# Value pages of the sample attention issued by GpSimd instead of SyncE

## The diff under test

The loop over value pages moves, with its waits, from SyncE's program to a new function that GpSimd runs after it has built the queries. SyncE keeps keys, the memory's keys and the prompt's values, and issues a sample's four key groups without values in between. Buffers, semaphores and what TensorE waits for stay as they are.

```diff
-    EARLY_PAGES = 10
...
             if b:
                 sp.wait_ge(used5, use_of[("msc", b - 1)] + 1)
                 sp.dma_start(mks[:, :, :], I["cache_mem_k"][0][b]).then_inc(mk_in, 16)
-                sp.wait_ge(used5, use_of[("pv", b - 1)] + 1)
-                sp.wait_ge(used5, use_of[("mpv", b - 1)] + 1)
-            else:
-                after_heads(sp, "products_done")
-            for v in range(UP):
-                if v == EARLY_PAGES:
-                    keys_of(b, GROUPS - 1, pages)
...
-                sp.dma_start(v_ring[:, v, :], src).then_inc(v_in[v // 8], 16)
...
+            keys_of(b, GROUPS - 1, pages)
             if b == 0:
                 after_heads(sp, "mem_stored")
                 sp.dma_start(mks[:, :, :], I["cache_mem_k"][0][b]).then_inc(mk_in, 16)
+
+    def value_pages(pool):
+        pool.wait_ge(table_in, 16)
+        for b in range(DEC_B):
+            if b:
+                pool.wait_ge(used5, use_of[("pv", b - 1)] + 1)
+                pool.wait_ge(used5, use_of[("mpv", b - 1)] + 1)
+            else:
+                after_heads(pool, "products_done")
+            for v in range(UP):
+                if v < PAGES:
+                    src = I["cache_v"][0][bass.ds(page(pool, b, v), 1)].rearrange("a p h d -> p (a h d)")
+                else:
+                    src = I["cache_mem_v"][0][b].rearrange("(t p) h d -> t p (h d)", p=P)[v - PAGES]
+                pool.dma_start(v_ring[:, v, :], src).then_inc(v_in[v // 8], 16)
+                if v == 0:
+                    if b == 0:
+                        after_heads(pool, "even_rows_stored")
+                        after_heads(pool, "odd_rows_stored")
+                    pool.dma_start(vn[:, :], O["new_v_sample"][0][b].rearrange("t h d -> t (h d)")
+                                   ).then_inc(vn_in, 16)
 
     def on_pool(pool):
...
                              qmT[:, h, SEQ:NT].rearrange("p (b t) -> p b t", b=DEC_B)).then_inc(built, 1)
+        value_pages(pool)
```

## The computation

```python
def dsa_sample(q, k, v, qi, wi, kidx, cache_k, cache_v, cache_kidx, page_table):
    # B = 8 samples, T = 8 tokens, 16 pages of 128 past keys each, 8 heads of 64
    ...
    sc = jnp.where(causal[None], indexer_scores(qi, wi, kidx_all), -jnp.inf)
    _, idx = lax.top_k(sc, topk)
    ...
    k_sel = jnp.where(is_new, k[bidx, nidx], cache_k[phys, off])
    v_sel = jnp.where(is_new, v[bidx, nidx], cache_v[phys, off])
    return sparse_core(q, k_sel, v_sel, valid)

def mem_attend(qm, mk, mv):          # 4 heads of 128, 256 memory tokens per sample
    s = jnp.einsum("bthd,bmhd->bthm", qm, mk) * (DH_MEM ** -0.5)
    p = jax.nn.softmax(s, axis=-1)
    return jnp.einsum("bthm,bmhd->bthd", p, mv)
```

## Baseline

| Quantity | Before |
|---|---|
| median of 3 runs | 3012.39 us |
| the profiled execution's own time | 3014.49 us |
| its span in the trace | 3012.8 us |
| mean granted TensorE clock | 0.984 |
| TensorE busy | 2876.1 us (95%) |
| VectorE busy | 2349.3 us (78%) |
| ScalarE busy | 1238.0 us (41%) |
| GpSimd busy | 1177.3 us (39%) |
| bytes on SyncE's queue (q1) | 330.41 MB |
| bytes on GpSimd's queue (q0) | 4.20 MB |

### Profiler output for the unedited kernel

The page is one execution under the profiler, slowest core; times in us unless marked ns, Lnnn a source line. Parts: engine busy times, 40 slices in busy tenths (PEclk is TensorE's granted clock), DMA queues, the critical chain, the costliest instruction groups (busy, mean ns, idle before and its releaser), DMA issues. The chain is left out here.

```text
span 3012.8 us, 56764 instructions
## 1 busy us (share of the span) xinstructions
PE 2876.1 (95%) x21204; PEld 2724.2 (90%) x21204; DVE 2349.3 (78%) x3880; ACT 1238.0 (41%) x2380; POOL 1177.3 (39%) x823
## 2 busy tenths in 40 slices
PE   6999989999999999999988999989999999899999
PEld 6999989999899999999875777689889999899999
DVE  8888897777749999999964666547478888977776
ACT  5444444444433333234434555522344444434443
POOL 4555545545443331223235000021355555445452
PEclk8999999999999999999998999989999999999999
DMA  5333322332322222222246677634533333233331
GB/s 158 92 92 100 97 81 88 92 92 85 116 57 86 86 86 73 84 71 67 63 148 221 239 252 241 240 104 136 153 97 101 100 95 94 79 92 108 100 93 60
DMA packets 359407, 340.35 MB, mean 113 GB/s; under 512 B 16831, under 2 KB 293666, under 8 KB 359134
## 3 DMA queue, kind: packets, MB, share of 16 engines
q1 hardware_dynamic: 354430, 330.41, 35.3%
q0 software_dynamic: 4128, 4.20, 0.5%
q10 hardware_dynamic: 576, 2.10, 0.2%
HBM read 299.60 MB, written 37.05 MB: 112 GB/s over the span
## 5 line engine op out<-in xcount | busy, mean ns | idle before, releaser
L294 PE MATMUL bank<-op_r_ffn,w_hi 128*128 128x256 f32 (+1 forms) x2992 | 581.6, 292 | 30.9 <-DVE op_r_ffn L275 15.7
L294 PEld LDWEIGHTS bank<-op_r_ffn,w_hi 128*128 128x128 f32 x2992 | 476.5, 191 | 37.7 <-issue 35.1
L294 PE MATMUL bank<-op_r_ffn,w_lo 128*128 128x256 f32 (+1 forms) x1496 | 433.8, 290 | 0.0
L294 PE MATMUL bank<-h_hi,w_hi 128*128 128x362 f32 (+1 forms) x1272 | 422.3, 332 | 6.8 <-ACT qi L2023 2.6
L435 POOL TENSOR_TENSOR w_lo<-sums_ffn,w_hi 128x512 fp32r<-128x512 f32 x214 | 317.5, 1492 | 263.1 <-ACT w_hi L431 263.1
L294 PE MATMUL bank<-h_lo,w_hi 128*128 128x362 f32 (+1 forms) x1272 | 418.8, 329 | 0.0
L294 PE MATMUL bank<-h_hi,w_lo 128*128 128x362 f32 (+1 forms) x1272 | 418.4, 329 | 0.0
L294 PE MATMUL bank<-op_r_ffn,more_hi_ffn 128*128 128x288 f32 (+1 forms) x1936 | 376.4, 292 | 15.0 <-ACT s_ffn L575 5.3
L294 PEld LDWEIGHTS bank<-op_r_ffn,more_hi_ffn 128*128 128x128 f32 x1936 | 307.9, 191 | 18.7 <-issue 9.4
L435 POOL TENSOR_TENSOR more_lo_ffn<-sums_ffn,more_hi_ffn 128x512 fp32r<-128x512 f32 x138 | 207.0, 1507 | 227.3 <-ACT more_hi_ffn L431 227.3
L294 PEld LDWEIGHTS bank<-op_r_ffn,w_lo 128*128 128x128 f32 x1496 | 286.9, 192 | 0.0
(11 more groups left out here) (425 smaller groups left out, 7225.3 us busy)
## 6 DMA issues: line engine op xcount, KB each, us to landing
raw<-in_w_ffn_in SPq DMA_DIRECT2D x132, 512.0 KB, 3.9
raw_ffn<-in_w_ffn_out SPq DMA_DIRECT2D x88, 512.0 KB, 3.5
v_ring<-in_cache_v SPq DMA_DIRECT2D x128, 256.0 KB, 4.5
raw<-in_w_in SPq DMA_DIRECT2D x53, 512.0 KB, 5.0
raw_ffn<-in_w_ffn_in SPq DMA_DIRECT2D x44, 512.0 KB, 3.8
kt_two<-in_cache_k SPq DMA_DIRECT2D x88, 256.0 KB, 3.6
kept_g<-stage SPq DMA_DIRECT2D x24, 544.0 KB, 3.1
gate<-kept_g SPq DMA_DIRECT2D x24, 544.0 KB, 3.6
```

Of the source, the lines that this page charges most:

```text
L294: mm = pe.matmul(out, left, right, start=(start and i == 0 and j == 0), stop=(stop and i == n - 1 and j == 2))
```

## On the chip

The kernel now needs 0.58% more time.

The kernel became slower: 3033.14 us, the median of 5 runs (3025.24 to 3038.41), against 3012.73 us before, the median of 5 (3010.69 to 3015.02). The ratio is 1.0058 with a 95% interval of 1.0047 to 1.0068, and the medians lie 20.4 us apart. The profiled execution took 3038.41 us with a span of 3036.5 us, so its trace shows 23.7 us more than that of before.

What follows compares the result with a forecast made beforehand. The prediction took TensorE, nearly always busy in the attention, as the bound, with only transfer waits to win. Stall and low clock gave -6 us, new value wait +2, so -4 us: 3008.5 us, range 3002 to 3018.

Steps and rivals of the forecast that it cites:

- the term of the sum for samples 1 to 7: Value pages of the later samples: 32.4 us available for 17 x 1.13 = 19 us and a landing, so no wait.
- TensorE's only wait for transfers is sample 0's fourth key group: In the attention TensorE is nearly always busy; essentially one transfer wait, 4.95 us in sample 0, can be won.
- the key group of sample 0 leaves about 6 us earlier, and 1 us of its stall is left: SyncE, freed of values, issues sample 0's fourth key group about 6 us earlier; about 4 us of stall goes, 1 us stays.
- most of the 2 us of low clock behind that stall goes: After sample 0's stall the clock fell to 0.59 for 5 us, costing some 2 us; most of that was to go.
- a net gain of 4 was forecast: Whole kernel: 6 us won at sample 0's stall and low clock, less 2 us of new wait, gives -4 us.
- a page costs 1.13 us to issue, and a larger one perhaps more: GpSimd's issue pace, from 32 KB pages: 1.13 us against SyncE's 0.46; 256 KB pages may cost more.
- sample 0's values cost 1 to 2 us of new wait: Sample 0's values land near 1665, value product ready near 1667.5: nearly a tie, so 1 to 2 us of wait.
- The strongest rival named, an issue of 2 us a page: GpSimd's issue near 2 us per 256 KB page overruns eight samples by about 6 us: near 3055 us; no own chance.

## Review

### Why the prediction was wrong

It forecast 3008.5 us with a range of 3002 to 3018; 3033.14 us were measured, 20.4 us more than before, outside the range and on the other side.

- **The main cause, which no step of the prediction held: the values delay the keys.** The prediction asked of samples 1 to 7 only whether the value pages would arrive before the value product, found that they would (right), and wrote "no wait". So the term of the sum for samples 1 to 7 was put at nothing, and that is the step that failed. It did not ask what 4.7 MB issued over 20 us by a second engine does to the 1 MB key group that leaves in the midst of it. SyncE's single program had held eight of the eighteen loads back until the keys were issued. Without that order the fourth group's key pages took 4.5 to 5.4 us to land instead of 3.2 to 3.9, and TensorE waited 17.1 us for keys instead of 5.2, once in each of the eight samples. Behind seven of these eight waits the granted clock fell to 0.50, which cost more than the waits themselves: TensorE's busy time in the attention grew by 14.7 us for the same matmuls.
- **How it is shown.** With the ten-page order restored by a wait and the page numbers loaded early, all values still on GpSimd, the kernel took 3011.2 us beside 3012.03 for the kernel before. With half the bytes per page and the same issues it took 3017.68 beside 3014.1. With only sample 0's values on GpSimd it took 3010.94 beside 3014.1. Not tested is whether values on another engine's queue than GpSimd's would delay the keys as much.
- **That TensorE's only wait for transfers is sample 0's fourth key group.** Right for the kernel before but for 0.25 us in sample 7, and read as if it stayed so. That no other key group waited was a property of the schedule: before, ten value pages of sample 1 left in 5.2 us, the transfers ebbed to 79 GB/s (1689.5 to 1692 us, the row below), and the keys had the DMA engines nearly to themselves.
- **That the key group of sample 0 leaves about 6 us earlier, and 1 us of its stall is left.** It left at 1647.02 us instead of 1649.73; as the attention began about 2 us later in this execution, that is between 4 and 5 us earlier, into engines that were nearly full (busy share 0.98), and its pages took 4.5 us to land instead of 3.9. A stall of 2.56 us was left; the sign was right.
- **That most of the 2 us of low clock behind that stall goes.** None of it went: behind the shorter stall the granted clock was 0.50 for 5 us, against 0.59 before. With sample 0 alone on GpSimd it was 0.65, and the kernel gained 3.2 us, where a net gain of 4 was forecast; the interval of the ratio (0.9976 to 1.0001) takes in no gain at all.
- **That a page costs 1.13 us to issue, and a larger one perhaps more.** 1.15 us was measured; 256 KB cost GpSimd no more than 32 KB. What was missed is that 0.61 us of it is the load of the page number: with the numbers loaded early the pace was 0.58 us. The Trainium skill, on the page "DMA: Bandwidth & Descriptors" in the section "Latency and other measured facts", gives `tensor_load` a floor of about 600 ns. If the load of the page number is counted as one, the trace agrees, with 0.61 us.
- **That sample 0's values cost 1 to 2 us of new wait.** None came.
- **The strongest rival named, an issue of 2 us a page, was the wrong one.** It looked for slowness in the engine that issues, not in the engines that move the bytes. The trace of before had warned: 380 GB/s with full engines from 1657 to 1662 us, right behind the one stall, and 385 GB/s during it.

The stretch of sample 0's stall and the ebb ahead of sample 1's keys, both in the kernel before (stretch, its us, busy of five engines, clock, DMA share, GB/s), and the issue of sample 0's fourth key group after the change:

```profile
1649.70:1656.40 6.70, 1.76 (x16) 1.54 (x16) 1.20 (x5) 0.78 (x3) 0.00 (x0) 0.84 1.05 385
...
1689.50:1692.00 2.50, 2.50 (x20) 1.15 (x20) 0.41 (x2) 1.46 (x5) 0.00 (x0) 1.00 0.25 79
```

```profile
1647.02 1.93 SPq L3003 DMA_DIRECT2D kt_two<-in_cache_k  x4
```

On two queues the Trainium skill says, on the same page in the section "Queues, rings and completion order", that each DMA engine takes packets from the queues it has work for in turn. This fits the 1.47 MB of values and 1.13 MB of keys that moved side by side in 8.4 us. GpSimd's packets were larger (1.47 MB in 444 against 1.13 MB in 616); whether that gave its queue more than an even share was not separated.

Three repairs that mend part of the fault failed, and they belong to the explanation. Letting GpSimd hold after ten pages until the fourth key group has landed came too late at its slow pace: 14.9 us of waits for keys, 3031.07 us. The same hold after six pages cleared the keys (0.8 us of waits after sample 0) but left twelve loads, 12 us of issuing, and made the values late by 19.0 us: 3035.7 us. Page numbers loaded early, without a hold, put all loads ahead of or beside the keys: 31.0 us of waits, 3052.93 us. The early numbers need the hold, and the hold needs the early numbers. Even both together only return to the time of before, since all that was forecast to be won was sample 0's single stall and the low clock behind it. A slow pace also costs time without a second queue: with all loads on SyncE, each value page's number loaded anew and the fourth key group issued after eight pages, the kernel took 3026.08 us beside 3014.18.

### What to carry to other kernels

One engine's program that issues two streams of transfers is also what orders them. Before a stream is moved to another queue, list what the old program held back behind what, and ask for each load with a deadline which bytes will travel beside it; a load that was in time with little slack is the one that will be late. If the stream moves, the order has to be put back with a wait, and the pace of the new engine, with its register loads, must be fast enough to keep that order and still meet the deadline.

### What the runs showed of the hardware

- An issue on GpSimd took 0.54 us for 256 KB as for 32 KB, and a page number loaded right before it 0.61 us more; with the numbers at hand 15 pages left in 8.73 us.
- Key pages of 256 KB landed in 3.2 to 3.9 us in the kernel before, in 4.5 to 5.4 us with GpSimd issuing a page every 1.15 us, and in 6.5 to 8.8 us with a page every 0.58 us (medians of a sample's fourth group).
- In the changed kernel the seven stalls of TensorE of 1.6 to 3.8 us for keys were followed by 5 us at a mean granted clock of 0.50 to 0.66; the one of 1.09 us was not (1.00). Nor is it a fixed rule: with the early page numbers and the hold after ten pages together a stall of 2.65 us was followed by 5 us at 1.00.
- What a stall costs in all differs. In the changed kernel 11.9 us more of waits came with 20.4 us in the medians, with the page numbers loaded early and no hold 25.8 us more with 38.8 us, and with the hold after six pages 17.2 us more with 21.6 us.
- The changed kernel's 5 runs spread over 13.2 us, those of before beside them over 4.3 us; but 19 runs of the kernel before, beside the experiments, spread over 18.4 us (3003.24 to 3021.6). So the spread of a few runs says nothing of the two queues.
